# A streaming-encoder step on 8 cores: plain fp32 projections on the sample core, another load and norm order on the prompt cores, and eight matmuls on zeros ahead of the first projection

## The diff under test

On the sample core the ring has 12 places and no tile is rounded or split: TensorE multiplies the fp32 tile by fp32 activations once, and GpSimd has almost nothing to do. On the prompt cores x is loaded in quarters between the first tiles; its squares are summed by quarter; it is scaled, rounded and split by blocks of 128 tokens; the norm factor is read from PSUM; all odd tiles among the first eight are split on VectorE; the silu of the memory gates comes behind the softmax of the memory attention, and the last group of values behind its output; of the output projection, all parts but that of the last head are issued for two tiles ahead of the rest; the pairs of layer 1 have 17 places instead of 14, several of which are released one by one. On all cores TensorE runs eight matmuls on a tile of zeros at the start.

```diff
@@ -125,12 +125,16 @@
             self.carried = PT * CHUNK
             self.carries = [(0, (d - 1) * CHUNK, (PT + 1 - d) * CHUNK) for d in range(1, PT, 2)]
-            self.early_raw = [T_OUT0 + 2 * EARLY_OUT + 2 * i for i in range(4)]
+            self.ring = 2 * RING
+            self.early_raw = [T_HEAD + 14, T_HEAD + 20, T_HEAD + 26, T_OUT0 + 2 * EARLY_OUT + 2]
+            self.raw_order = [("h", 1), ("h", 2), ("h", 3), ("h", 0), ("u", 0), ("u", 1), ("in", 2), ("in", 3), ("in", 4), ("in", 5),
+                              ("in", 0), ("in", 1)]
+            self.freed = {("u", 0): ("out", KT - 1), ("in", 4): ("mk", 1, 1), ("in", 5): ("mk", 1, 3),
+                          ("in", 0): ("mv", 1, MT - 1, 0), ("in", 1): ("mv", 1, MT - 1, 1)}
+            self.bias_at = ("in", 1)
             self.mem_again = T_HEAD + 13
-            self.once = 0
-            self.raw_ring = 10
...
             self.carries = [(0, 0, 2 * KEYS)]
-            self.early_raw = [T_HEAD + 16, T_HEAD + 22] + [T_OUT0 + 2 * EARLY_OUT + 2 * i for i in range(1, 5)]
-            self.once = 2
+            self.early_raw = [T_HEAD + 14, T_HEAD + 18, T_HEAD + 22] + [T_OUT0 + 2 * EARLY_OUT + 2 * i for i in range(1, 5)]
+            self.raw_order = [("first", 0), ("first", 1), ("top", 0), ("h", 0), ("h", 1), ("h", 2), ("h", 3), ("u", 0), ("u", 1),
+                              ("u", 2), ("in", 2), ("hi", 2), ("in", 0), ("hi", 0), ("in", 1), ("hi", 1), ("v", 0)]
+            self.ring = RING
+            self.freed = {("u", 0): ("out", KT - 1), ("in", 2): ("mk", 1, MH - 1), ("in", 0): ("mv", 1, MT - 1, 0),
+                          ("in", 1): ("mv", 1, MT - 1, 1)}
+            self.bias_at = ("in", 1)
             self.mem_again = T_OUT0 + 2 * EARLY_OUT
-            self.raw_ring = 12
             self.when = {"s": [2, 3, 5, 7], "t": [4, 5, 7, 8], "v": [5, 6, 8, 9]}
...
     names += [("zm", m) for m in range(MH)] + [("qm", m) for m in range(MH)] + [("k", 0)]
-    names += [("v", g, t) for g in range(V_EARLY, SBH // 2) for t in range(sh.vblocks)] + [("q", 0)]
+    names += [("v", V_EARLY, t) for t in range(sh.vblocks)] + [("q", 0)] + [("v", V_EARLY + 1, t) for t in range(sh.vblocks)]
...
+    raw_at = {("h", i): h_at + i * UNIT for i in range(4)}
+    raw_at |= {("in", i): ring_at + i * UNIT for i in range(sh.ring // 2)}
+    raw_at |= {("u", i): u_at + i * UNIT for i in range(2 if sh.past else 3)}
+    assert u_at + (2 if sh.past else 3) * UNIT <= work
+    if not sh.past:
         assert work + 4 * (2 * NK + 7 * NQ + 3 * SB) <= first1
-        raw_at += [u_at + 4 * (UT * NO + 2 * 2 * 512), v_at + 4 * sh.streams * SWT * KEYS]
-        assert raw_at[-1] + UNIT <= u_at and raw_at[-2] + UNIT <= top[0]
-    w1 = [place(f"w1_{i}", [RING1_UNIT, KT, P], at) for i, at in enumerate(raw_at)]
+        raw_at |= {("hi", i): w_hi_at + i * UNIT for i in range(3)}
+        raw_at |= {("first", i): first1 + i * UNIT for i in range(2)}
+        raw_at |= {("top", 0): end0, ("v", 0): v_at + 4 * sh.streams * SWT * KEYS}
+        assert raw_at["v", 0] + UNIT <= u_at
+    w1 = [place(f"w1_{i}", [RING1_UNIT, KT, P], raw_at[name]) for i, name in enumerate(sh.raw_order)]
+    again = [i for i, (name, _) in enumerate(sh.raw_order) if name in ("h", "in", "hi", "v")]
+    once = len(w1) - len(again)
     def slot1(p):
-        turn, i = divmod(p - sh.once, sh.raw_ring)
-        return (p, 0) if p < sh.once else (sh.once + i, turn)
+        if p < len(w1):
+            return p, 0
+        turn, i = divmod(p - len(w1), len(again))
+        return again[i], turn + 1
+    def before_in_slot(p):
+        return again[p - len(w1)] if p < len(w1) + len(again) else p - len(again)
...
+            ks = slice(half * KT // 2, (half + 1) * KT // 2)
+            sp.dma_start(mt[:, ks, :], a["mem"][:, ks, :]).then_inc(S(f"mem_in{half}"), 16)
+        def load_x(q):
+            ks = slice(q * KT // 4, (q + 1) * KT // 4)
+            sp.dma_start(x_tok[:, ks, :], a["x"][:, ks, 0:NK]).then_inc(S(f"x_in{q}"), 16)
         sp.dma_start(gains[:, :, :, :], a["gains"].rearrange("p (c l k) -> p c l k", c=3, l=2)).then_inc(S("gains_in"), 16)
-        load_mem()
+        load_mem_half(0)
+        load_mem_half(1)
         load_tile(0)
         load_tile(1)
+        load_x(0)
+        load_tile(2)
+        load_x(1)
         for dst, src in ((consts[:, :], a["consts"]), (sink[:, :], a["sink"]), (bt[0:NBUCKET, :], a["buckets"]), (rb[0:NBUCKET, :], a["rel_bias"])):
             sp.dma_start(dst, src).then_inc(S("consts_in"), 16)
-        sp.dma_start(x_tok[:, :, :], a["x"][:, :, 0:NK]).then_inc(S("x_in"), 16)
-        for w in range(2, LEAD):
-            load_tile(w)
+        load_tile(3)
+        load_tile(4)
+        load_tile(5)
+        load_x(2)
+        if sh.past:
+            load_x(3)
+            for w in range(RING, sh.ring):
+                load_tile(w)
...
                 load_raw(sh.early_raw.index(w))
         for n in range(len(sh.early_raw), PAIRS):
-            if n >= sh.raw_ring + sh.once:
-                pair_used(sp, n - sh.raw_ring)
-            elif n == len(sh.early_raw):
-                projected(sp, ("mv", 1, MT - 1, 1))
+            if n >= len(w1):
+                pair_used(sp, before_in_slot(n))
+            elif sh.raw_order[n] in sh.freed:
+                projected(sp, sh.freed[sh.raw_order[n]])
             load_raw(n)
...
@@ -667,6 +714,9 @@
         def weights(w):
+            if sh.past:
+                pe.wait_ge(S(f"w_in{w % sh.ring}"), 16 * (w // sh.ring + 1))
+                return w % sh.ring
...
@@ -684,6 +734,12 @@
             out = claim(name) if first else ps[:, bank(name), :]
             s = weights(w)
+            if sh.past:
+                for k in ks:
+                    i = mm(out[:, 0:n], w_in[:, s, k, :], src[:, k0 + k, cols], first and k == 0)
+                if last:
+                    finish(i, name)
+                return i
             for k in ks:
...
+        idle = stat.rearrange("p a b c -> p (a b c)")
+        for _ in range(8):
+            mm(ps[:, NORM_BANK, :], idle[:, 0:P], idle[:, :], True)
         for n, _ in enumerate(mem_project(0)):
-            if n == 0:
+            if n == 2:
                 pe.wait_ge(S("consts_in"), 16 * 4)
                 mm(ps[0:SWH, O_BANK, 0:REL], rb[0:NBUCKET, 0:SWH], bt[0:NBUCKET, :], True).then_inc(S("bias_ready"), 1)
                 pe.wait_ge(S("sq_summed"), 1)
...
                 i.then_inc(S("sum_done"), 1)
-            if n == 2:
+            if n == 5:
                 pe.wait_ge(S("ln_done"), 1)
                 norm_sum(1, NK)
-        pe.wait_ge(S("tok_lo"), 4)
         def head_values(g):
             s = weight_pair(t_value(g))
             for t in range(sh.vblocks):
-                values(("v", g, t), (h[:, :, 0, :], h[:, :, 1, :]), slice(t * P, (t + 1) * P), P, s)
+                if g == 0:
+                    pe.wait_ge(S("tok_lo"), 2 + t + 1)
+                values(("v", g, t), (h,) if sh.past else (h[:, :, 0, :], h[:, :, 1, :]), slice(t * P, (t + 1) * P), P, s)
...
-            pe.wait_ge(S("u_lo_done"), UT if c else MH + KT)
-            i = project_pair(("out", m), t_out0(m, c), u, slice(0, NQ), NQ, first=c == 0, last=c == 1, k0=c * KT)
+        def project_out0(m, c, ks=range(KT), last=True):
+            if c == 0:
+                seen = MH + KT
+            else:
+                seen = UT if SBH - 1 - KT in ks else UT - 1
+            pe.wait_ge(S("u_done" if sh.past else "u_lo_done"), seen)
+            i = project_pair(("out", m), t_out0(m, c), u, slice(0, NQ), NQ, first=c == 0, last=c == 1 and last, k0=c * KT, ks=ks)
             if c == 0:
...
         project_out0(3, 0)
+        last_head = SBH - 1 - KT
+        for m in range(2):
+            project_out0(m, 1, ks=[k for k in range(KT) if k != last_head], last=False)
         for m in range(KT):
-            for c in range(2):
-                if c or m >= EARLY_OUT:
-                    project_out0(m, c)
+            if m >= EARLY_OUT:
+                project_out0(m, 0)
+            project_out0(m, 1, ks=[last_head] if m < 2 else range(KT))
         for n, _ in enumerate(mem_project(1)):
...
             act.wait_ge(S("sum_done"), n + 1)
-            A(dst[:, 0:cols], ps[:, NORM_BANK, 0:cols], ACT.Ln, bias=eps[:, :], scale=1.0 / D).then_inc(S("ln_done"), 1)
+            A(ln[:, 0:cols], ps[:, NORM_BANK, 0:cols], ACT.Ln, bias=eps[:, :], scale=1.0 / D).then_inc(S("ln_done"), 1)
             act.wait_ge(S("ln_done"), n + 1)
-            A(dst[:, 0:cols], dst[:, 0:cols], ACT.Exp, scale=-0.5).then_inc(S("rstd_done"), 1)
...
-                ks = slice(half * KT // 2, (half + 1) * KT // 2)
-                act.wait_ge(S("tok_scaled"), 2 * n + half + 1)
-                A(dst[:, ks, :], src[:, ks, :], ACT.Copy).then_inc(S("tok_hi"), 1)
-        round_tokens(0, mh_hi, mem_gained)
+            dst = ln if dst is None else dst
```

(183 more changed lines are left out.)

172 lines of the change are left out of this document (87 added, 85 removed).

## The program it belongs to

```python
for i in range(DEPTH):                     # DEPTH = 2, D_MODEL = 1024
    hp, hs = rmsnorm(xp, pre_norm[i]), rmsnorm(xs, pre_norm[i])
    mk_p, mv_p = project_mem(mem_prompt, mem_norm[i], w_mem_kv[i])
    # one combined projection: q, k, v | memory query | gate z
    # layer 0: stick-breaking attention, 12 heads of 128
    # layer 1: sliding-window attention, 24 heads of 64, 3 kv heads
    om_p = mem_attend(qm_p, mk_p, mv_p)    # 4 heads into 256 memory tokens
    xp = xp + rmsnorm(gate_out(o_p, om_p, z_p, w_out[i]), post_norm[i])
    # and the same for the sample (xs), with cached keys and values

def project_mem(mem, g, w):
    return split_cols(rmsnorm(mem, g) @ w, (MEM_W, MEM_W))
def gate_out(o, om, z, w):
    return (concatenate([o, om]) * silu(z)) @ w
```

## Baseline

| | |
|---|---|
| time, median of 3 runs | 513.03 us (511.78 to 523.11) |
| profiled execution: its own time, span of its slowest core | 516.17 us, 514.5 us (core 3) |
| spans of the prompt cores 0 to 6 | 510.6, 504.2, 507.2, 514.5, 511.3, 506.7, 497.8 us |
| span of the sample core 7 | 509.3 us |
| core 3 busy: TensorE, VectorE, ScalarE, GpSimd | 445.4, 278.8, 177.7, 189.0 us |
| core 3, TensorE busy in 0 to 20, 20 to 40, 40 to 60 us | 5.2, 15.4, 11.5 us |
| core 3, TensorE busy in 340 to 400 us | 48.8 us of 60 |
| core 3, TensorE busy in 428 to 495 us, in 495 to 515 us | 60.0 us of 67, 5.3 us of 20 |
| core 3, granted TensorE clock (share of full speed) in 40 to 60 us, mean | 0.74, 0.948 |

### Profiler output for the unedited kernel

One profiled execution on the slowest core, in us unless ns is written; L12 is line 12 of the kernel. 1 busy time (PEld: TensorE's weight loads), 2 busy tenths in 40 slices (PEclk: granted clock), 3 DMA queues, 4 the chain that ended last, 5 costly groups with the idle time before them and its releaser, 6 DMA issues.

```text
span 514.5 us, 8477 instructions; the slowest of 8 cores (497.8 to 514.5 us)
## 1 busy us (share of the span) xinstructions
PE 445.4 (87%) x3054; PEld 404.8 (79%) x3054; DVE 278.8 (54%) x467; ACT 177.7 (35%) x272; POOL 189.0 (37%) x79
## 2 busy tenths in 40 slices
PE   0773999996999799999999999989939999799960
PEld 0673999996799699999999999989939897466640
DVE  2796211149631756677776666674667913534312
ACT  2556022123310644544445554433363100223300
POOL 0159735447700755444445555553343000000000
PEclk9987899999799899999999999998978999989995
DMA  6983222269213653363533344468973069999931
GB/s 163 319 268 118 81 88 83 83 203 246 84 38 96 168 157 106 105 206 110 184 111 103 120 127 125 126 143 294 313 272 124 2 189 311 308 307 336 332 131 26
DMA packets 29536, 86.27 MB, mean 168 GB/s; under 512 B 5304, under 2 KB 9968, under 8 KB 29360
## 3 DMA queue, kind: packets, MB, share of 16 engines
q1 hardware_dynamic: 29488, 85.66, 53.9%
HBM read 82.18 MB, written 4.64 MB: 169 GB/s over the span
## 4 chain that ended last, share of the span: by engine, by line
PE 62%; DMA 15%; DVE 11%; SPq 5%; issue 4%; ACT 1%; POOL 0%; DVEq 0%; ACTq 0%; POOLq 0%
PE ps L653 61%; DMA prompt_w<-weights 9%; DMA prompt_w_in<-weights 3%; SPq L534 3%; DMA prompt_x_tok<-x 3%; DVE prompt_rstd L1251 2%; DVE prompt_u L1417 1%; DVE prompt_mem_silu L1374 1%; DVE prompt_sig L1372 1%; DVE prompt_mem_p L1373 1%; DVE prompt_mem_p L1372 1%; SPq L503 1%; PE ps L656 1%; DVE prompt_sig L1373 1%; DVE prompt_yT L1255 0%
## 5 line engine op out<-in xcount | busy, mean ns | idle before, releaser
L635 POOL TENSOR_TENSOR prompt_w_lo<-prompt_w_in,prompt_w_hi 128x1024 fp32r<-128x1024 f32 x75 | 188.8, 2541 | 210.2 <-ACT prompt_w_hi L1065 128.1
L653 PE MATMUL ps<-prompt_h,prompt_w_hi 128*128 128x384 f32 (+1 forms) x448 | 137.1, 379 | 4.2 <-DVE prompt_mem_q L1354 2.6
L1065 ACT ACTIVATE prompt_w_hi<-prompt_w_in 128x1024 fp32r<-128x1024 f32 x88 | 91.0, 1051 | 84.3 <-DMA prompt_w_in<-weights 84.1
L653 PE MATMUL ps<-prompt_h,prompt_w_lo 128*128 128x192 f32 (+1 forms) x352 | 102.5, 291 | 0.0
L653 PEld LDWEIGHTS ps<-prompt_h,prompt_w_hi 128*128 128x128 f32 x448 | 84.8, 192 | 12.3 <-issue 4.6
L653 PEld LDWEIGHTS ps<-prompt_h,prompt_w_lo 128*128 128x128 f32 x352 | 67.5, 192 | 4.5
L653 PE MATMUL ps<-prompt_w_hi,prompt_h 128*128 128x256 f32 x384 | 69.5, 283 | 0.0
L653 PEld LDWEIGHTS ps<-prompt_w_hi,prompt_h 128*128 128x128 f32 x384 | 60.0, 192 | 0.4 <-issue 0.4
L653 PE MATMUL ps<-prompt_w_lo,prompt_h 128*128 128x256 f32 x192 | 54.3, 283 | 0.0
L653 PE MATMUL ps<-prompt_u,prompt_w_hi 128*128 128x384 f32 x128 | 40.6, 385 | 11.2 <-DVE prompt_w_lo L1284 6.9
L653 PE MATMUL ps<-prompt_w,prompt_h 128*64 128x256 f32 (+4 forms) x320 | 37.4, 370 | 4.6 <-DMA prompt_w<-weights 4.5
(11 more groups left out here) (171 smaller groups left out, 696.0 us busy)
## 6 DMA issues: line engine op xcount, KB each, us to landing
prompt_w_in<-weights SPq DMA_DIRECT2D x88, 512.0 KB, 4.7
prompt_w<-weights SPq DMA_DIRECT2D x26, 1024.0 KB, 18.8
prompt_mem_tok<-mem SPq DMA_DIRECT2D x4, 512.0 KB, 6.6
prompt_x_tok<-x SPq DMA_DIRECT2D x1, 2048.0 KB, 14.6
bias_full<-bias_rows SPq DMA_DIRECT2D x1, 1152.0 KB
prompt_bias<-bias_full SPq DMA_DIRECT2D x2, 576.0 KB, 13.9
out_mk<-prompt_mem_kT SPq DMA_DIRECT2D x2, 512.0 KB, 13.3
out_mv<-prompt_mem_v SPq DMA_DIRECT2D x2, 512.0 KB, 15.0
```

The lines of the kernel that those rows point to most:

```text
L635: G.tensor_tensor(w_lo[:, s, :, :], w_in[:, s, :, :], w_hi[:, s, :, :].bitcast(F32), ALU.subtract).then_inc(S("w_lo_done"), 1)
L653: return nc.tensor.matmul(out, lhs, rhs, start=start, stop=True, skip_group_check=True)
L1065: A(w_hi[:, w % RING, :, :], w_in[:, w % RING, :, :], ACT.Copy).then_inc(S("w_hi_done"), 1)
```

## A guess before measuring

TensorE bounds the prompt cores, 445 us busy out of 514.5, so only its idle time, about 70 us, can be won. Head, middle and tail savings sum to 20 to 25 us, giving 488 us, 8 in 10 between 477 and 501 us.

## Timing with the edit

The edit cost 2.0% of the run time.

The changed kernel takes 524.72 us (median of 4 runs) against 518.07 us of the kernel before beside it; the ratio is 1.0196, with a 95% interval of 1.0128 to 1.0264. It is slower by about 2%, where 488 us were forecast. (The two medians are of all runs; runs in which one half of the chip ran at a lower clock are left out of every ratio, so the ratio is not the quotient of the medians.) The profiled execution of the changed kernel spans 519.7 us on its slowest core, core 2; the sample core spans 471.4 us instead of 509.3 us.

What follows compares the result with a forecast made beforehand.

Steps and rivals of the forecast that it cites:

- The head: Start of prompt cores: memory projections run from some 13 to 40 us, values start at 41 to 44 us; 8 to 10 us less.
- The memory attention: Middle of prompt cores: silus of the memory gates placed behind the softmax save 2 to 3 us.
- The output projection and the memory tokens of layer 1: Middle of prompt cores: output parts ahead of the last head's gate and a cheaper memory-token remainder save 4 to 5 us.
- The tail: End of prompt cores: three more slots and finer release move 3 to 4 MB of weights earlier; 6 to 7 us less.
- The sample core: Sample program: one fp32 matmul, estimated 300 ns, replaces two of 358 and 232 ns; over 100 us saved on 480 pairs.
- The zeros: Start of the kernel: eight matmuls on zeros fill time in which nothing could run; 0 to 1 us.
- The way to the other side: In the head TensorE waits for VectorE's new order, early loads delay ring tiles: 506 us; within 2% 0.09, slower 0.03.

## Looking back

### Why the prediction was wrong

The forecast was 488 us, from 20 to 25 us less idle time of TensorE in four stages of the prompt cores. The kernel came out at a ratio of 1.0196.

**The main cause.** In three of the four stages the change put an operation that TensorE needs behind other work in the fixed order of ScalarE or VectorE, and TensorE stood 12.2 us, 5.4 and 8.3 us, and 7.3 us at these places. The sum of the forecast had these waits at nothing. With the three places mended (one rounding moved forward; four silus and one tile rounding moved back; the memory tokens of layer 1 prepared as before) the ratio was 0.9897 (0.9827 to 0.9967), 15 us less than the changed kernel. One by one the repairs brought it to 1.0036, 1.0037 and 1.0120; the last interval (1.0056 to 1.0184) overlaps that of the changed kernel, so for the third place the stage times speak and not the ratio. Each engine here keeps its order: ScalarE idled 2.93 and 2.14 us waiting for blocks of x while tile 9 stood behind them. The Trainium skill says the same in PSUM — Partial Sum Buffer, Engine vs sequencer instructions: the queues of ScalarE, VectorE and GpSimd are strictly first in, first out. By that rule, the trace agrees.

**The head (forecast: 8 to 10 us less, by loading x in quarters between the first tiles).** It won 0.4 us. The step that failed is that the values, the first projections of x, would start when x and the memory projection were ready. They need two tiles, and the second was rounded behind four blocks of x, at 52.7 us. With that rounding moved, the values started at 49.5 us instead of 56.7 us and the time fell by 8 us.

Two rows were also misread. The wait of 17.3 us for rounded weights was put down to the 2 MB of x ahead of tile 2, but 14.4 us of it came before the first matmul, and only 2.9 us were behind the load of x. And 51.4 us was taken for the start of the values, where TensorE resumed the memory projection; the values started at 58.9 us on that core, at 58.4 us in the median of cores 0 to 3. With the rounding moved they start at 49.7 us in that median, 8.7 us earlier than before. That this is the size forecast is chance, as the start it was counted from was misread. At the first move of values 5.6 us of it were left; TensorE worked at a granted clock of 0.50 in the first 4 us behind its wait of 6.0 us. The 41 to 44 us of the forecast were not reached: the last quarter of x landed at 33.4 us, behind seven tiles, where all of x had landed at 22.9 us, and the chain to the values starts there.

**The memory attention (forecast: 2 to 3 us less, from the silus of the memory gates behind the softmax).** Here the largest loss was made: the stage up to the keys of head 0 is 5.0 us shorter, the next one 10.7 us longer. The silus left a place where they cost 5 us and went to one where 9 us of them stood before the moves that free PSUM. And the sixth group of values, moved behind the attention, closed a ring: its tile gives the place to the tile that ScalarE waits for before it rounds what VectorE needs before it moves these values. With both places mended the longer stage fell from 59.3 to 47.4 us, and the time by 8 us. The two moves were tried together; that the silus are 5.4 and the ring 8.3 us of it is read from the trace alone.

**The output projection and the memory tokens of layer 1 (forecast: 4 to 5 us less, partly from a cheaper remainder).** The stage grew by 6.2 us. The remainder was moved from behind the fifth block of the output projection to behind the seventh, and TensorE waited 7.3 us for it. In VectorE's own time it is no dearer: six of the eight products with subtraction took 0.47 us each, so four take less than the 1.21 us of one old subtraction and the 0.35 us of each of its four products. But all eight stood on TensorE's way, where before two subtractions did (the products came earlier, in slack), and two of the eight took 2.6 us each, beside GpSimd. With the old form alone the stage fell by 4.0 us and the time by 4 us. The other 2.2 us stay open. A tile load is on the chain there, which took 9.4 to 10.1 us on cores 0 to 3 before and 10.0 to 13.7 us with the old form in the changed kernel; why is not shown.

**The tail (forecast: 6 to 7 us less, from more places for the weights of layer 1).** This held in kind: 5.1 us less. The transfers between 400 and 428 us rose to 249 GB/s, from 113 GB/s, and TensorE was busy 65.8 of 67 us, from 60.0, in 428 to 495 us.

**The sample core (forecast: over 100 us less, so that it no longer matters).** It no longer matters: its span fell by 38 us, from 509.3 to 471.4 us, and with the fp32 sample program alone the ratio was 1.0000 (0.9961 to 1.0040). But the sum was wrong. It added the mean times of the two matmuls, 358 and 232 ns, as if one ran behind the other; their records overlap, and a pair started every 0.23 us. In fp32 the two halves of a matmul start 0.11 us apart, so TensorE gained next to nothing (427.8 us busy before, 423.9 us after, about 10 us of it on zeros). The span fell because there was less to wait for.

**The zeros (forecast: 0 to 1 us).** Right: without them the ratio is 1.0187, with them 1.0196. The first sixteen matmuls behind them start 0.12 us apart and not 0.21 us, which is worth about 1.5 us at that place; a later wait swallowed it. Whether it would last with the head mended was not run.

**The way to the other side** was named, that in the head TensorE would wait for VectorE's new order, but with a time of 506 us, for the head alone and at a chance of 0.12 for anything but faster. It held in kind, on ScalarE more than on VectorE, and in three stages instead of one. The error of method is that the forecast took each old wait off the sum and did not walk the new order of ScalarE and VectorE for new ones.

**What is not explained.** Mending the order does not bring the forecast back: at 509 us the kernel is 21 us over it. Against the kernel before, the stage from the keys of head 1 to those of head 11 is 9.3 us longer there (150.0 against 140.7 us). One load of 512 KB on its chain took 19.7 us; it was issued 5 us behind the copy of the bias, where the kernel before had a pause of 18 us. With the silus and the rounding moved back alone, that load took 15.1 us (core 1) and that stage 145.7 us. The changed kernel took 141.4 us for it, so that repair alone already pays 4.3 us there, and the three together pay 4.3 us more. That is most of the difference between the 15 us that they give together and the 20 us that they give one by one. That the copy is the reason was not isolated.

### What to carry to other kernels

When a change reorders work on an engine that keeps its order, walk the new order beside TensorE's: for each tile or bank that TensorE needs next, ask what stands in front of the one operation that delivers it, and what that in turn waits for. Moves that free PSUM go ahead of everything that is not needed before the next bank, and a rounding of weights never behind a chain that waits for another engine. Time saved in one stage moves the later ones against the transfers, so look too at which load now meets which store. And before prices are summed, look at the single records behind a mean: whether they overlap, and whether they are of one kind.

### What the hardware showed that was not expected

- VectorE waited out GpSimd. A product with subtraction of 128 x 256 fp32 took 0.47 us on VectorE, but 2.6 us when it started 0.1 to 0.4 us into a tile subtraction of GpSimd (2.5 us long), and then it ended 0.3 us behind GpSimd. Two of the eight in layer 1 did so on each of the seven prompt cores. A mean over such a group (997 ns) is the price of neither.
- Without the matmuls on zeros the granted clock stayed at 1.00 between 20 and 40 us and the time was the same. The first sixteen real matmuls started 0.21 us apart without them and 0.12 us apart with them.
- Mean times of matmuls that follow each other do not add: records of 358 and 232 ns came in pairs 0.23 us apart.
- A load of 512 KB issued 4.7 to 6.2 us behind a copy of 1152 KB from one place in HBM to another took 10.7 to 19.7 us; issued 13.3 us or more behind it, 3.6 to 6.7 us. No run moved the copy alone.
